# Order of the residual and norm work in two output stages, one LayerNorm's steps a block earlier, the layout of convolution taps, and the order of the first blocks' loads

**Profile.** One profiled execution on the slowest core, in us unless ns is written; L12 is line 12 of the kernel. 1 busy time (PEld: TensorE's weight loads), 2 busy tenths in 40 slices (PEclk: granted clock), 3 DMA queues, 4 the chain that ended last, 5 costly groups with the idle time before them and its releaser, 6 DMA issues.

```text
span 1213.4 us, 18673 instructions; the slowest of 8 cores (1211.2 to 1213.4 us)
## 1 busy us (share of the span) xinstructions
PE 1167.9 (96%) x6364; PEld 607.9 (50%) x6364; DVE 643.8 (53%) x787; ACT 400.3 (33%) x685; POOL 98.7 (8%) x178
## 2 busy tenths in 40 slices
PE   4999999999999999999998999999997999999997
PEld 2444444454466666445663444444443566666443
DVE  3233322221398899867296788888566422222232
ACT  5368412234413211252744412211346511111111
POOL 2000000010111110001000111111000100000000
PEclk9899999999999999999999999999999999999999
DMA  8999843379666664325955999766348974444331
GB/s 211 191 212 204 184 71 87 107 148 190 112 104 105 105 107 71 103 93 119 200 98 168 214 151 138 113 115 119 122 106 228 238 145 70 70 70 70 88 91 47
DMA packets 44649, 157.30 MB, mean 130 GB/s; under 512 B 5760, under 2 KB 6912, under 8 KB 44528
## 3 DMA queue, kind: packets, MB, share of 16 engines
q0 software_dynamic: 25136, 90.68, 46.8%
q1 hardware_dynamic: 13200, 43.71, 11.9%
q10 hardware_dynamic: 6224, 21.71, 4.5%
HBM read 211.60 MB, written 36.37 MB: 204 GB/s over the span
## 4 chain that ended last, share of the span: by engine, by line
PE 89%; ACT 4%; issue 3%; DVE 2%; DMA 2%; ACTq 1%; DVEq 0%; SPq 0%; POOLq 0%
PE psg L480 29%; PE psu L485 29%; PE psd L518 26%; ACT sb_xn L711 2%; PE psd L539 2%; DVE sb_stg L923 1%; PE psd L562 1%; PE pst L574 1%; DMA sb_w<-wgu 1%; DMA sb_stg<-xp 1%; ACTq L444 0%; ACT sb_xa L719 0%; ACT sb_sd L713 0%; PE psd L582 0%; ACT sb_xb L766 0%
## 5 line engine op out<-in xcount | busy, mean ns | idle before, releaser
L518 PE MATMUL psd<-sb_w,sb_h 128*128 128x512 bf16 (+1 forms) x1496 | 326.1, 379 | 0.0
L899 DVE TENSOR_TENSOR sb_h<-psu,sb_sg 128x368 bf16<-128x368 f32 (+1 forms) x220 | 131.8, 599 | 266.6 <-PE psu L485 255.3
L676 ACT ACTIVATE sb_sg<-psg 128x368 f32<-128x368 f32 (+1 forms) x220 | 115.6, 526 | 416.7 <-PE psg L480 416.6
L518 PEld LDWEIGHTS psd<-sb_w,sb_h 128*128 128x128 bf16 (+1 forms) x1496 | 147.6, 99 | 171.7
L480 PE MATMUL psg<-sb_xb,sb_w 128*128 128x368 bf16 x1200 | 211.5, 319 | 0.8 <-ACT sb_sg L676 0.5
L485 PE MATMUL psu<-sb_xb,sb_w 128*128 128x368 bf16 x1200 | 211.5, 319 | 0.0
L480 PE MATMUL psg<-sb_xa,sb_w 128*128 128x512 bf16 x800 | 192.3, 384 | 5.8 <-ACT sb_xa L719 3.0
L485 PE MATMUL psu<-sb_xa,sb_w 128*128 128x512 bf16 x800 | 190.6, 381 | 0.0
L711 ACT ACTIVATE sb_xn<-sb_stg 128x1024 bf16<-128x1024 f32 (+1 forms) x68 | 71.7, 1054 | 278.2 <-DVE sb_stg L923 271.3
L480 PEld LDWEIGHTS psg<-sb_xb,sb_w 128*128 128x128 bf16 x1200 | 117.0, 98 | 70.9 <-issue 1.3
L485 PEld LDWEIGHTS psu<-sb_xb,sb_w 128*128 128x128 bf16 x1200 | 117.4, 98 | 69.6
(11 more groups left out here) (99 smaller groups left out, 558.6 us busy)
## 6 DMA issues: line engine op xcount, KB each, us to landing
sb_w<-wgu POOLq DMA_DIRECT2D x88, 512.0 KB, 14.8
sb_w<-wd POOLq DMA_DIRECT2D x44, 512.0 KB, 6.0
xr<-sb_stg ACTq DMA_DIRECT2D x32, 512.0 KB, 3.6
sb_stg<-xr SPq DMA_DIRECT2D x32, 512.0 KB, 4.8
sb_stg<-xp SPq DMA_DIRECT2D x30, 512.0 KB, 10.4
xr<-bout POOLq DMA_DIRECT2D x16, 512.0 KB, 9.4
sb_w<-win POOLq DMA_DIRECT2D x12, 512.0 KB, 16.8
yp<-sb_stg SPq DMA_DIRECT2D x8, 512.0 KB, 2.6
```

What stands on the lines that cost most here:

```text
L518: ins = e.matmul(psd[DNO[x] % 2][0:rows, :], lhsT=h[:, j, c0:c0 + rows], rhs=flat_w(n0, flat), start=(j == 0), stop=(j == JC - 1))
L676: e.activation(out=dst[:, 0:N], in_=psg[UNIT_NO[u] % 2][:, 0:N], func=AF.Silu).then_inc(a_g.s, 1)
L899: e.tensor_tensor(out=h[:, j, c0:c0 + N], in0=psu[UNIT_NO[u] % 2][:, 0:N], in1=sg_t[k][:, 0:N], op=ALU.mult).then_inc(v_un.s, 1)
```

**Starting point.**

| what | value |
|---|---|
| time, median of 3 runs | 1215.75 us (1215.07 to 1271.07) |
| the profiled execution's own time | 1214.91 us |
| its span, slowest core | 1213.4 us (cores 1211.2 to 1213.4 us) |
| mean granted TensorE clock | 0.991 to 0.994 |
| PE / DVE / ACT busy | 1167.9 / 643.8 / 400.3 us (96 / 53 / 33%) |
| PE busy from 0 to 42 us | 21.09 us |
| PE busy from 635 to 681 us (out of group 0) | 39.70 of 46 us |
| PE busy from 828 to 908 us (down of group 0) | 79.54 of 80 us |
| PE busy from 908 to 951 us (out of group 1) | 34.82 of 43 us, granted clock 0.96 |

**Computes.**

```python
def hybrid_layer(x, ...):
    x = x + 0.5 * swiglu(rmsnorm(x, g1), w1g, w1u, w1d)            # phases "n1", "f0", "d1"
    h = rmsnorm(x, gm)
    z = h @ w_in + b_in
    u = z[..., :C_CONV] * jax.nn.sigmoid(z[..., C_CONV:2 * C_CONV])
    c = depthwise_causal_conv(u_ext, w_dw, b_dw)                    # width 31, 512 channels
    c = jax.nn.silu(layernorm(c, ln_g, ln_b))                       # over the channels
    q = multiscale_pool(p_ext, pos0, w_pool, pool_scale)
    x = x + jnp.concatenate([c, q], axis=-1) @ w_out + b_out        # phase "out"
    x = x + 0.5 * swiglu(rmsnorm(x, g2), w2g, w2u, w2d)             # phases "f1", "d2"
    return x, ...
# one layer; y = rmsnorm(x, norm_final)
# per core: 2128 columns of d_model 1024, d_ff 2816
```

**Modification.** Five edits: in `out_phase` both halves of a block are added before the block ahead of it is normalised, and in group 1 the final norm of block 7 moves from the end of the down phase to behind the first block's two adds. The steps of group 1's LayerNorm run one block earlier in the down phase, and those of its third tile, which stood in the out phase, now end in the down phase. Before the out phase of group 0, VectorE does 10 tap steps and not 6. The taps lie in the constants channel group by channel group (31 adjacent values), not 4 values apart. At the start the load of block 4 waits until block 2 has landed, the second weight load waits for block 4 and not 5, and ScalarE squares block 6 before it copies block 4 out of PSUM, and block 7 before it copies block 5.

```diff
-LN_AT = (4, 3)
+LN_AT = (4, 2)
@@ ScalarE: ln_second(i)
-                if i == 2:
+                if i == 1:
                     ln_copies(1, 0)
-                elif i == 3:
+                elif i == 2:
                     ln_mean(1, 0)
                     ln_copies(1, 1)
                     ln_std(1, 0)
-                elif i == 4:
+                elif i == 3:
                     ln_mean(1, 1)
                     ln_copies(1, 2)
+                    ln_std(1, 1)
+                elif i == 4:
+                    ln_out(1, 0)
                 elif i == 5:
-                    ln_std(1, 1)
-                    ln_out(1, 0)
                     ln_mean(1, 2)
-                elif i == 6:
                     ln_std(1, 2)
                     ln_out(1, 1)
+                elif i == 7:
+                    ln_out(1, 2)
@@ ScalarE: the first blocks
             deviation(("n1", 4))
-            for b in range(5, 8):
-                deviation(("n1", b))
-                if b < 7:
-                    evacuate(("n1", b - 1))
+            deviation(("n1", 5))
+            deviation(("n1", 6))
+            evacuate(("n1", 4))
+            deviation(("n1", 7))
+            evacuate(("n1", 5))
@@ ScalarE: out phase of group 1
                 if i >= 2:
                     evacuate(("out", b - 2))
-                if i == 1:
-                    ln_out(1, 2)
@@ VectorE: conv, sample_conv
-                    ... scalar=cc(C_WDW + k * 4 + c), in1=acc, ...
+                    ... scalar=cc(C_WDW + c * CONV_W + k), in1=acc, ...
-                taps = consts[:, C_WDW:C_WDW + 4 * CONV_W].rearrange("p (k c) -> p c k", c=4)[:, c, :]
+                taps = consts[:, C_WDW + c * CONV_W:C_WDW + (c + 1) * CONV_W]
@@ VectorE: beside_second(n)
-                if n < 6:
-                    conv(3 - n % 2 if n < 5 else len(pending["conv"]))
+                if n < 4:
+                    conv(3 - n % 2 if n < 3 else len(pending["conv"]))
+                elif n == 6:
+                    ln_var(1, 0)
+                elif n == 7:
+                    ln_inverse(1, 0)
                 elif n == 8:
-                    ln_var(1, 0)
+                    ln_scale(1, 0)
                 elif n == 9:
-                    ln_inverse(1, 0)
-                elif n == 10:
-                    ln_scale(1, 0)
-                elif n == 11:
                     ln_var(1, 1)
                     ln_shift(1, 0)
...
                 elif n == 15:
-                    ln_inverse(1, 2)
+                    ln_shift(1, 2)
@@ VectorE: down_phase, out_phase
-                    if i == 1 and f == 1:
+                    if i == 1 and f == 1 and (G, b) != (0, BLOCKS[0][-1]):
                         finish(v)
                     residual(v, 0, ("o", b, 0), 1.0)
+                    residual(v, 1, ("o", b, 1), 1.0)
                     if i:
                         normalise(("out", b - 1))
-                    residual(v, 1, ("o", b, 1), 1.0)
-                    if G == 1 and i == 0:
-                        ln_scale(1, 2)
-                    elif G == 1 and i == 1:
-                        ln_shift(1, 2)
+                    elif G == 1:
+                        finish(("d2", b - 1))
@@ VectorE: before the out phase of group 0
-            conv(6)
+            conv(10)
@@ GpSimd: second weight load
-            e.wait_ge(*x_landed(("n1", 5)))
+            e.wait_ge(*x_landed(("n1", 4)))
@@ SyncE: loads of the blocks
+                if v == ("n1", 4):
+
+                    e.wait_ge(*x_landed(("n1", 2)))
```

More of the change, by code:

```diff
@@ L949, in conv @@
                         e.wait_ge(v_cv.s, v_cv.at((G, c, k - 1)))
-                    ins = e.scalar_tensor_tensor(out=acc, in0=ubuf[:, c, k:k + Np], scalar=cc(C_WDW + k * 4 + c), in1=acc, op0=ALU.mult, op1=ALU.add)
+                    ins = e.scalar_tensor_tensor(out=acc, in0=ubuf[:, c, k:k + Np], scalar=cc(C_WDW + c * CONV_W + k), in1=acc, op0=ALU.mult, op1=ALU.add)
                     ins.then_inc(v_cv.s, 1)
@@ L1065, in beside_second @@
             def beside_second(n):
-                if n < 6:
-                    conv(3 - n % 2 if n < 5 else len(pending["conv"]))
+                if n < 4:
[4 more added lines that the diff above has]
+                    ln_inverse(1, 0)
                 elif n == 8:
-                    ln_var(1, 0)
+                    ln_scale(1, 0)
                 elif n == 9:
-                    ln_inverse(1, 0)
-                elif n == 10:
-                    ln_scale(1, 0)
-                elif n == 11:
                     ln_var(1, 1)
                     ln_shift(1, 0)
+                elif n == 10:
+                    ln_inverse(1, 1)
+                elif n == 11:
+                    ln_scale(1, 1)
                 elif n == 12:
[L1079 to L1082, removed]
                     ln_var(1, 2)
                     ln_shift(1, 1)
+                elif n == 13:
+                    ln_inverse(1, 2)
+                elif n == 14:
+                    ln_scale(1, 2)
                 elif n == 15:
-                    ln_inverse(1, 2)
+                    ln_shift(1, 2)
             def down_phase(f, G):
@@ L1317, in _consts_array @@
     wdw = np.asarray(inp["w_dw"][0], np.float32)
-    for k in range(CONV_W):
-        put(C_WDW + k * 4, wdw[k])
+    for i in range(4):
+        c[:, C_WDW + i * CONV_W:C_WDW + (i + 1) * CONV_W] = wdw[:, i * 128:(i + 1) * 128].T
     return c
```

**Effect.** Faster: a run takes 1.0% less time than it did.

The changed kernel takes 1202.86 us (median of 4 runs, 1202.35 to 1204.93) against 1215.83 us; the ratio is 0.9895, 95% interval [0.9878, 0.9912]. It is 13.0 us faster, and less than 2%. Runs in a slower state of the chip, such as one of the four of before (1271.07 us) and one of the four with the weight loads held back (1305.24 us, where the others took 1196.78 to 1197.76 us), are left out of the ratios.

What follows compares the result with a forecast made beforehand. TensorE is busy nearly throughout, so only its idle time in the touched stages can be won: 2.3 + 8 + 1.2 = 11.5 us, of which 10.5 is taken. Forecast 1205.2 us, 8 in 10 between 1200 and 1211.

Steps and rivals of the forecast that it cites:

- 2.3 us for the out stage of group 0: Out stage of group 0: adding both halves before normalising removes TensorE's waits for adds except the head's, 2.3 us.
- 8 for that of group 1: Out stage of group 1: of 8.2 us of waits about 1.5 stay, and 1.3 of clock is added: 8 us.
- 1.2 for the start: Kernel start: ScalarE's copies of blocks 6 and 7 come about 1.2 us sooner, less than the 1.48 us wait.
- 1 us of caution: Whole sum: 10.5 us taken of 11.5 us, since the start could keep its time.
- the small waits: Out stage of group 0: TensorE's waits for residual adds, 4.7 us less 2.4 at the head, fall away: 2.3 us.
- the head wait: Head of group 0's out stage: 2.4 us stays; four more taps cost 4.9 us, faster sample products may return about that.
- a wait of the tap steps for ScalarE's copy: Before group 0's out stage: tap steps can't begin until ScalarE has copied the first channels' accumulators; no size given.
- the final norm of block 7 leaves the path: Head of group 1's out stage: this norm, ending ahead of the first adds, causes the 4.8 us wait, which moving it removes.
- the long wait and the clock behind it: Head of group 1's out stage: one 4.8 us wait, then slow matmuls losing about 1.3 us at half clock.
- The down stage: Down stage: claimed to hardly change, with no term in the sum.

**Why the prediction came out right, and where its steps did not.**

The prediction was 1205.2 us, within 1200 to 1211, and the kernel took 1202.86 us: right in direction and size. Its sum came from three terms, 2.3 us for the out stage of group 0, 8 for that of group 1 and 1.2 for the start, less 1 us of caution; each is judged by what undoing a part cost. An out stage is the stretch in which TensorE multiplies the blocks with `w_out` and VectorE adds the products to the staged blocks.

**The cause of the measured outcome** is the new order of the adds and the new start of the kernel, with the new layout of the taps beside them: with LayerNorm's schedule (and six tap steps) and the final norm of block 7 back where they were, so with these three edits alone, the kernel took 1202.75 us against 1202.86 us with all five. With only the order of the adds put back the changed kernel took 1207.91 us, 5.05 us more; with only the start put back 1207.32 us, 4.5 us more. If the parts are taken to add up, some 3.5 us of the 13.0 us are left. They fit the faster sample products, VectorE's products of the sample rows with the taps (2.22 us and not 3.79): the wait at the head of group 0's out stage, 2.4 us before, is gone when they are fast and six tap steps follow. But the tap layout was not run alone, and that part stays argued. The other two edits do shorten the out stage of group 1, from 42.66 to 37.76 us on average, and bring the slowest core nothing: they cost 2.1 us in the out stage of group 0, and what is left of the gain goes to late reloads.

**Out stage of group 0, predicted 2.3 us from the small waits; the head wait stays.** The stage shrank from 36.16 to 32.31 us, 3.85 us. The adds' order is 3.3 us of it (35.65 us with that order put back). The mechanism was right and the term undersized: the listed waits start from the matmuls' modelled ends, 0.17 us behind the moment at which the next could have begun. The wait at the head went from 2.4 to 1.9 us as argued: four more taps cost 4.9 us, the sample products gave back 4 x 1.57 = 6.3 us, and 0.9 us of the difference went into a wait of the tap steps for ScalarE's copy, as the prediction had said it might. What the prediction did not see is that the four taps kept the wait alive: with six taps it is zero, and the stage lasts 30.25 us.

**Out stage of group 1, predicted 8 us, most of it because the final norm of block 7 leaves the path.** Measured 7.9 us on the mean of the cores, but the step of the argument holds by half only. TensorE's 4.8 us wait near the head of this stage was not the norm's place as such: with the norm put back alone the kernel took 1201.89 us and lost nothing. The norm waits for a root that ScalarE computes, and the root stood behind a LayerNorm output step and a table load; with the norm and LayerNorm both back where they were the wait is 4.79 us again, with either one moved it is 1.8 us or less. The prediction read the last link of the chain, VectorE, and gave it the whole wait, so it did not see that moving the norm and moving LayerNorm are two ways to win the same time. In sizes it came close: its 8 us were 6.1 for the long wait and the clock behind it and 1.9 for the small waits, and the runs give 4.9 us for moving the norm, LayerNorm or both (42.66 to 37.76 us) and 3.0 for the rest of the change, mostly the order of the adds (45.63 to 42.66 us). It also read the clock on the slowest core of before alone, 0.96 in this stage, where the other seven had 0.89.

**What was missing altogether: the reloads.** The waits and the clock that could be won in group 1 come to about 10 us a core (45.63 to 35.66 us on the best one), and the slowest core kept 5.5 us less (41.15 us). The shortened stage leaves the reloads of blocks no slack: the DMA engines are busy for 0.90 to 0.96 of the stretch from 901 to 937 us, against 0.80 to 0.86 from 906 to 952 us before. With four weight loads held until block 15 every core needs 35.5 us and the kernel 1197.52 us, 5.3 us less. So what a further edit earns in this stage is lost again to late reloads on some cores. That fits the finding that LayerNorm's schedule put back made the kernel faster (1198.21 us): the four taps' 2.1 us return, and a stage held up by 3.0 us near its head has almost no late blocks behind it (all cores at 38.1 to 38.8 us). How the delay and the reloads work together there was not isolated.

**The down stage, predicted to change hardly,** did not: from the end of one out stage to the start of the next it is 0.1 us. The prediction was right there. But it counted LayerNorm's move as part of the gain of 8 us, and beside the other edits the move costs 4.65 us.

**The start, predicted 1.2 us from ScalarE's order.** The first out stage begins 2.1 us sooner than in the kernel before, and 3.2 us sooner than with the start put back, each on the mean of the cores of one profiled run. The prediction left out the loads: TensorE waited 1.5 to 3.5 us for the first weights on seven cores and now at most 1.3 us. The mechanism that it did price, a shorter wait for ScalarE's copies, is not seen: on the mean of the cores those waits grew from 1.7 to 3.6 us in the first 60 us, while those for weights fell from 2.0 to 0.4 us and those for the first blocks' norms from 15.0 to 12.9 us.

**The sum.** On the mean of the cores the change gained 15.1 us, of which the prediction had left out 1.1 us behind the second out stage and undersized the start and the out stage of group 0. The spread of the cores, which it left out too, took 2.1 us back. So that 13.0 us came out near its 10.5 us is in part luck: what it left out on one side and on the other nearly made up for each other.

**What to carry to other kernels.**

Before a wait is given to the instruction that ended it, follow the chain back over every engine: two edits that each cut one chain are alternatives, and are not to be added (here 42.66 us with neither, 38.24 and 37.36 with one, 37.76 with both). When a stage that stores and reloads its blocks is shortened by a fifth, compare one block's store and reload with the time that its buffers allow, and look at what else the DMA engines carry there; holding prefetches that nobody needs yet can be worth more than the next edit. Judge such a change by all cores and not by the slowest one's profile: a spread that grows from 2 to 8 us is itself the finding.

**What the runs showed of the hardware.**

- An instruction of 1984 products a partition on VectorE took 3.79 us with its float32 operand read at a stride of four values (16 bytes), and 2.22 us with the values adjacent; nothing else of it was changed. The Trainium skill, page SBUF — State Buffer, section Door 1: The DMA port swizzle, says that memory is read in lines of 16 bytes, and that every access that crosses to another line pays; a stride of four 4-byte values is just such a line each time. The two durations agree with that. They do not bear out the same section's figure of 4 fp32 values as the stride that is free, if a stride of exactly four is meant: it took 1.7 times as long.
- On the slowest core of the changed kernel, stores and reloads of 512 KB took 13.1 and 9.6 us (medians) to land in a stretch with four 512 KB weight loads spread over it, and 6.8 us each with those loads held to its last 5 us. The DMA engines were busy for 0.90 to 0.96 of that stretch on the eight cores, and for 0.87 to 0.89 with the loads held.
- Waits of TensorE of 4.79 us, and of 2.31 us on the changed kernel's slowest core, were followed by groups of four matmuls of up to 1.9 us instead of 1.03 us. The granted clock of the changed kernel's slowest core was 0.95 from 901 to 937 us, that is, for a part of the stretch it was the lower of its two levels, 1.2 GHz. Waits of 1.90 us at the head of group 0's out stage and of 1.62 us at the head of group 1's left the groups behind them at 1.03 us. The length of the wait alone does not decide it: with the order of the adds put back, two cores (1 and 3) waited 3.04 us in group 1's out stage and went on at 1.02 us a group and a granted clock of 1.00, while the other six had 0.92 to 0.96 over the stage. Behind a wait of 4.8 us it fell on every core of both kernels that have one, to 0.89 to 0.96.
